# Output projection of a two-layer decoder trunk: six of eight row pairs computed as seven half-size products

### Which function is being tuned?

```python
for l in range(2):
    xn = rmsnorm(x, norm_mix[l])
    ...
    merged = g[:, :, 0] * br_a + g[:, :, 1] * br_b + g[:, :, 2] * br_c + g[:, :, 3] * br_d
    x = x + merged @ w_o[l]                     # the output projection, 2048 x 2048
    h, st = causal_dwconv(rmsnorm(x, norm_ffn[l]) @ ffn_up[l], past_ffn[l], ffn_dw[l])
    h_g, h_v = jnp.split(h, 2, axis=-1)
    x = x + (jax.nn.silu(h_g) * h_v) @ ffn_down[l]
y = rmsnorm(x, norm_final)
```

### Which lines change?

In each layer the first two pairs (four rows) of the output projection stay row by row; pairs 2 to 7 go through `seven`, with PSUM banks 0 to 3 and 4 to 7 in turn. The operand sums (`ox`, and the difference written over half of the merged rows) are made by VectorE between and after the four plain rows. The residual rows have six buffers instead of four. For a pair, VectorE first adds the squares of the two rows before, then takes the partial sums; ScalarE makes the first copy of a pair ahead of the stores of the rows before. The norm sums move from behind the first row of the up-projection to behind the second (q) and third (p). The declarations of the semaphores and the row numbers modulo 6 in other places are left out of the diff.

```diff
-    XR = [fv(STO, T), fv(STO + T, T), ACC[0], ACC[1]]
+    XR = [fv(STO, T), fv(STO + T, T), ACC[0], ACC[1], ACC[2], ACC[3]]
...
+    OPLAIN = 2
+    OXO = [MIXO + 2240 + 256 * i for i in range(9)] + [MIXO + 5088 + 256 * i for i in range(15)]
+    U2O, U3O = fv(SWO + 1536, 512), fv(SWO + 2048, 512)
...
-        return 8 if w[0] in ("P", "U") else 11
+        return 8 if w[0] in ("P", "U", "O") else 11
...
+        if w[0] == "O" and w[3] == OPLAIN:
+            return None
...
-        def norm_sums(st, o):
-            ps = qslot("r", st)
-            e.wait_ge(s.dve_done, at["ss", st, "q"])
-            P.done(e.matmul(ps[:, 0:512], ONES, ss(st, o, o + 512), start=True, stop=True), "q", "r", st)
+        def norm_sums(st, o, halves="qp"):
+            if "q" in halves:
+                ps = qslot("r", st)
+                e.wait_ge(s.dve_done, at["ss", st, "q"])
+                P.done(e.matmul(ps[:, 0:512], ONES, ss(st, o, o + 512), start=True, stop=True), "q", "r", st)
+            if "p" not in halves:
...
+                    if late == 5:
+                        e.wait_ge(s.dve_done, at["ox", w[1]])
...
-                if late in (1, 3):
-                    e.wait_ge(s.dve_done, at["xd" if late == 1 else "xf3", w[1]])
+                if late in (1, 3, 5):
+                    e.wait_ge(s.dve_done, at[{1: "xd", 3: "xf3", 5: "xo3"}[late], w[1]])
...
-            for m in range(2, 16):
+            def out_seven(p):
+
+                w = ("O", l, 0, p)
+                v = raw(w)
+                b = 4 * (p % 2)
+
+                def ends(x):
+                    t = PQ[b + 3] if x else qslot("h", w, bank=b + 3)
+                    for k in range(16):
+                        i = e.matmul(t[:, 81 * x:81 * x + 81], v[:, x, k, :], mg(k)[:, 1024:T], start=k == 0,
+                                     stop=k == 15)
+                    if x:
+                        P.done(i, "h", w)
+
+                seven(w, (b + 1, b, b + 2), lambda k: mg(k)[:, 0:512], lambda k: mg(8 + k)[:, 0:512],
+                      lambda k: mg(8 + k)[:, 512:1024], lambda k: ox(0, k), lambda k: ox(1, k),
+                      lambda k: mg(k)[:, 512:1024], lambda k: ox(2, k), ends, late=5 if p == OPLAIN else 0)
+                at["wuse", w] = P.n
+
+            for m in range(2, 2 * OPLAIN):
                 w = ("O", l, 0, m // 2)
                 landed(w)
                 first(("wo", l, m), 0, 16, lambda k: raw(w)[:, m % 2, k, :], lambda k, a, b: mg(k)[:, a:b])
                 rest(("wo", l, m), 0, 16, lambda k: raw(w)[:, m % 2, k, :], lambda k, a, b: mg(k)[:, a:b])
                 at["wuse", w] = P.n
+            for p in range(OPLAIN, 8):
+                out_seven(p)
...
-                    if g == 0:
-                        norm_sums(st, 0)
+                    if g == 1:
+                        norm_sums(st, 0, "q")
+                    if g == 2:
+                        norm_sums(st, 0, "p")
...
-            for m in range(16):
-                b_ = m % 4
+
+            def gained(m, ph):
+                a, b = (0, 512) if ph == "q" else (512, T)
+                e.wait_ge(s.dve_done, at["x1", l, m, ph])
+                g = PRM[:, O_NF + 16 * l + m:O_NF + 16 * l + m + 1]
+                A.done(act(out=XG[:, m, PRE + a:PRE + b], in_=XR[m % 6][:, a:b], func=AF.Copy, scale=g),
+                       "xg", fst, ph, m)
+
+            def squared(m, ph):
+                a, b = (0, 512) if ph == "q" else (512, T)
+                if m >= 3:
+                    e.wait_ge(s.dve_done, at["ssadd", fst, ph, m - 2])
+                dst = SIG[m % 2][:, a:b] if m else ss(fst, a, b)
+                A.done(act(out=dst, in_=XR[m % 6][:, a:b], func=AF.Square), "sq", fst, ph, m)
+
+            def stored(m):
+                XS[m % 6].by([e.dma_start(out=x1_d[m], in_=XR[m % 6])], "xs", l, m)
+
+            def row_out(m):
                 for ph in "qp":
-                    a, b = (0, 512) if ph == "q" else (512, T)
-                    e.wait_ge(s.dve_done, at["x1", l, m, ph])
-                    g = PRM[:, O_NF + 16 * l + m:O_NF + 16 * l + m + 1]
-                    A.done(act(out=XG[:, m, PRE + a:PRE + b], in_=XR[b_][:, a:b], func=AF.Copy, scale=g),
-                           "xg", fst, ph, m)
-                    if m >= 3:
-                        e.wait_ge(s.dve_done, at["ssadd", fst, ph, m - 2])
-                    dst = SIG[m % 2][:, a:b] if m else ss(fst, a, b)
-                    A.done(act(out=dst, in_=XR[b_][:, a:b], func=AF.Square), "sq", fst, ph, m)
-                XS[b_].by([e.dma_start(out=x1_d[m], in_=XR[b_])], "xs", l, m)
+                    gained(m, ph)
+                    squared(m, ph)
+
+            def row_kept(m):
+                e.wait_ge(s.dve_done, at["x1", l, m, "p"])
+                stored(m)
...
+                    rstd(fst, 0, "q")
+                    rstd(fst, 0, "p")
                     e.wait_ge(s.dve_done, at["hb0", l])
-                    rstd(fst, 0)
-                    for i in range(4):
+                    for i in range(6):
...
-            def squares(m, sq):
-                for ph in "qp":
+                        e.wait_ge(s.xr_landed[m % 6], at["xr", l, m])
+                    tt(XR[m % 6][:, a:b_], src, XR[m % 6][:, a:b_], ADD, "x1", l, m, ph)
+
+            def squares(m, sq, halves="qp"):
+                for ph in halves:
                     a, b_ = (0, 512) if ph == "q" else (512, T)
                     e.wait_ge(s.act_done, at["sq", fst, ph, m])
                     own()
@@ -1770,11 +1851,65 @@
                     tt(d, d, sq[:, a:b_], ADD, "ssadd", fst, ph, m)
                     at["ss", fst, ph] = D.n
 
-            for m in range(16):
+            def out_sums(k):
+                lo, hi = mg(k), mg(8 + k)
+                own()
+                tt(ox(0, k), lo[:, 512:1024], lo[:, 0:512], SUB)
+                own()
+                tt(ox(1, k), hi[:, 512:1024], ox(0, k), SUB)
+                own()
+                tt(ox(2, k), hi[:, 0:512], ox(1, k), SUB, "ox", l)
+
+            def residual_pair(p):
+                w = ("O", l, 0, p)
+                m = 2 * p
+                base = (STO, ACO, ACO + 2 * T)[p % 3]
+                rows = fv(base, 2 * T).rearrange("p (x t) -> p x t", x=2)
+                if p > OPLAIN:
+                    squares(m - 2, SIG[0])
+                squares(m - 1, SIG[1])
+                for i in range(2):
+                    e.wait_ge(s.xr_landed[(m + i) % 6], at["xr", l, m + i])
+                e.wait_ge(s.act_done, at["u3", w])
+                kept = fv(SWO + 1536, 1024).rearrange("p (x t) -> p x t", x=2)
+                tt(rows[:, :, 512:1024], rows[:, :, 512:1024], kept, ADD, "u23", w)
+                own()
+                tt(rows[:, 1, 512:1024], pq("C", w), rows[:, 1, 512:1024], ADD, "c22", w)
+                if p < 7:
+                    weights_123(("O", l, 0, p + 1))
+                e.wait_ge(s.pe_done, at["h", w])
+                tt(rows[:, :, 1024:T], pq("h", w)[:, 0:162].rearrange("p (x t) -> p x t", x=2), rows[:, :, 1024:T],
+                   ADD, "x1", l, m + 1, "p")
+                free_q("h", w)
+                e.wait_ge(s.pe_done, at["m4", w])
+                tt(rows[:, :, 0:512], PSt[:, 4 * (p % 2):4 * (p % 2) + 2, :], rows[:, :, 0:512], ADD, "x1", l, m, "q")
+                at["x1", l, m + 1, "q"] = D.n
+                free_q("A", w)
+                free_q("B", w)
+                e.wait_ge(s.pe_done, at["m3", w])
+                tt(rows[:, 0, 512:1024], pq("C", w), rows[:, 0, 512:1024], ADD, "x1", l, m, "p")
+                free_q("C", w)
+                if p < 7:
+                    weights_4(("O", l, 0, p + 1))
+
+            for m in range(2 * OPLAIN):
                 residual(m)
                 if m > 1:
                     squares(m - 1, SIG[(m - 1) % 2])
-            squares(15, SIG[1])
+                if m < 2 * OPLAIN - 1:
+                    for k in range(3 * m, min(3 * m + 3, 8)):
+                        out_sums(k)
+                if m == 2 * OPLAIN - 2:
+                    weights_123(("O", l, 0, OPLAIN))
+                    weights_4(("O", l, 0, OPLAIN))
+            own()
+            for k in range(8):
+                tt(mg(k)[:, 512:1024], mg(k)[:, 512:1024], mg(8 + k)[:, 512:1024], SUB, "xo3", l)
+            for p in range(OPLAIN, 8):
+                residual_pair(p)
+            for ph in "qp":
+                squares(14, SIG[0], ph)
+                squares(15, SIG[1], ph)
...
-                if m >= 4:
-                    e.wait_ge(s.xs_landed[m % 4], at["xs", l, m - 4])
-                    e.wait_ge(s.act_done, at["sq", "f%d" % l, "p", m - 4])
+                if m >= 6:
+                    e.wait_ge(s.xs_landed[m % 6], at["xs", l, m - 6])
+                    e.wait_ge(s.act_done, at["sq", "f%d" % l, "p", m - 6])
...
+            x_again(4)
+            x_again(5)
             e.wait_ge(s.pe_done, at["b1", l, 23])
```

(61 more changed lines are left out.)

### Where does the old version spend its time?

How to read it: one execution, slowest core, us unless ns; L and a number is a source line. 1 busy time by engine, 2 the same in 40 slices (tenths; PEclk the granted TensorE clock), 3 DMA queues, 4 the chain that set the end, 5 groups by cost and what they waited for, 6 DMA issues and landing times.

```text
span 3811.2 us, 64012 instructions; the slowest of 8 cores (3802.0 to 3811.2 us)
## 1 busy us (share of the span) xinstructions
PE 3687.8 (97%) x23523; PEld 1848.2 (48%) x23953; DVE 2530.5 (66%) x3167; ACT 1240.4 (33%) x2089; POOL 149.0 (4%) x279
## 2 busy tenths in 40 slices
PE   7999999999999999999999999999999999999998
PEld 3444454544444455544444444545444444445544
DVE  5988745444688836886579895454437886478825
ACT  3212322223355403554322222222233552055502
POOL 0000000000000000000000000000000000000000
PEclk9999999999999999999999999999999999999999
DMA  9425244447544485445773334443484445754464
GB/s 226 89 53 91 36 90 79 74 78 192 127 83 82 105 201 125 84 81 134 188 156 74 62 56 72 81 79 74 98 222 83 84 79 141 190 101 87 78 165 129
DMA packets 89183, 412.56 MB, mean 108 GB/s; under 512 B 9904, under 2 KB 25520, under 8 KB 62512
## 3 DMA queue, kind: packets, MB, share of 16 engines
q0 software_dynamic: 40624, 272.91, 39.5%
q1 hardware_dynamic: 27936, 83.66, 7.0%
q10 hardware_dynamic: 20320, 51.87, 3.7%
HBM read 620.38 MB, written 60.91 MB: 179 GB/s over the span
## 4 chain that ended last, share of the span: by engine, by line
PE 79%; DVE 13%; issue 5%; DMA 1%; ACT 1%; SPq 0%; DVEq 0%; ACTq 0%
PE PS L570 41%; PE PS L383 11%; PE PS L374 11%; DVE AR L1346 7%; DVE AR L1343 5%; PE PS L384 2%; PE PS L668 2%; PE PS L662 2%; PE PS L476 2%; PE PS L638 1%; PE PS L738 1%; PE PS L832 1%; DMA AR<-xp 1%; PE PS L760 1%; PE PS L656 0%
## 5 line engine op out<-in xcount | busy, mean ns | idle before, releaser
L570 PE MATMUL PS<-AR 128*128 128x512 bf16 x8461 | 1889.9, 379 | 50.4 <-DVE AR L1343 31.9
L570 PEld LDWEIGHTS PS<-AR 128*128 128x128 bf16 x8715 | 840.3, 98 | 1041.7 <-issue 60.3
L1343 DVE TENSOR_TENSOR AR<-AR 128x512 bf16<-128x512 bf16 (+14 forms) x1261 | 1013.5, 827 | 326.3 <-ACT AR L1102 204.8
L1343 DVE TENSOR_TENSOR AR<-PS,AR 128x512 f32<-128x512 f32 (+10 forms) x840 | 577.2, 702 | 825.6 <-ACT AR L1102 301.3
L1346 DVE SCALAR_TENSOR_TENSOR AR<-AR 128x1137 f32<-128x1137 f32 (+6 forms) x954 | 928.4, 1013 | 86.0 <-ACT AR L1177 39.3
L383 PE MATMUL PS<-AR 128*128 128x512 bf16 x2587 | 695.2, 382 | 7.9 <-DVE AR L1365 3.1
L374 PE MATMUL PS<-AR 128*128 128x512 bf16 x2532 | 598.6, 384 | 36.8 <-DVE AR L1365 18.5
L384 PE MATMUL PS<-AR 128*128 128x81 bf16 (+2 forms) x2672 | 535.6, 201 | 4.6
L383 PEld LDWEIGHTS PS<-AR 128*128 128x128 bf16 x2672 | 260.9, 98 | 330.3 <-issue 16.0
L374 PEld LDWEIGHTS PS<-AR 128*128 128x128 bf16 x2608 | 247.8, 99 | 325.9 <-issue 43.7
L1177 ACT ACTIVATE AR<-AR 128x1137 f32<-128x1137 f32 x176 | 219.1, 1245 | 186.7 <-DVE AR L1343 178.0
(11 more groups left out here) (145 smaller groups left out, 1648.6 us busy)
## 6 DMA issues: line engine op xcount, KB each, us to landing
AR<-wb POOLq DMA_DIRECT2D x152, 1024.0 KB, 7.7
AR<-wb POOLq DMA_DIRECT2D x22, 2048.0 KB, 16.5
x_d<-AR ACTq DMA_DIRECT2D x80, 552.5 KB, 11.3
AR<-x_d SPq DMA_DIRECT2D x80, 552.5 KB, 5.7
AR<-wd POOLq DMA_DIRECT2D x24, 1408.0 KB, 13.0
AR<-wr POOLq DMA_DIRECT2D x48, 256.0 KB, 5.6
AR<-x SPq DMA_DIRECT2D x16, 552.5 KB, 6.8
AR<-wd POOLq DMA_DIRECT2D x8, 896.0 KB, 9.0
```

The source lines that it names most:

```text
L570: i = e.matmul(ps, lhs(k), rhs(k), start=fresh and k == 0, stop=k == n - 1, skip_group_check=True)
L1343: return D.done(e.tensor_tensor(out=out, in0=in0, in1=in1, op=op), *name)
```

### What were the times without the change?

| what | value |
|---|---|
| median of 3 runs | 3821.83 us (3821.35 to 3827.25) |
| the profiled execution's own time | 3812.75 us |
| its span, slowest core | 3811.2 us |
| busy, TensorE matmul | 3687.8 us, 97% |
| busy, VectorE | 2530.5 us, 66% |
| busy, ScalarE | 1240.4 us, 33% |
| granted TensorE clock, mean of a core | 0.994 to 0.996 |

### What did the forecast say?

The prediction took TensorE to bound the kernel in the output projection. 20.9 us of gain, less 3.6 us of waits inside pairs and 1 us for the first pairs, made 16 us less: 3805 us, range 3798 to 3814 us.

### Faster or slower?

The edit hardly moved the run time (-0.36%).

Median of 7 runs each: 3810.31 us against 3821.35 us, 11 us less. The ratio is 0.9964 with the interval [0.9952, 0.9977], that is 14 us less, with 9 to 18 us inside the interval, of the 20.9 us that TensorE's own work was to become shorter.

A forecast was written before the change was run, and what follows sets the result against it.

The forecast's parts named there:

- Gain of TensorE's work: Output projection: six pairs in each of two layers go from 15.01 to 13.27 us, 20.9 us less.
- Waits inside the pairs: Output projection: TensorE's last product waits for VectorE's squares and third copy, 0.2 to 0.4 us a pair, 3.6 us summed.
- The first seven-product pair: Output projection: operand sums, eight of which start only behind the last plain row, cost about 0.5 us per layer.
- Late rows: Output projection: rows or weights 2.4 us late in each of twelve pairs would give about 3830 us; held for unlikely.
- Later norm sums: Up-projection: cost about nothing, since VectorE next waits for the fourth row anyway.
- The sum: Whole kernel: 16 us less, about 3805 us; chances 0.87 faster by over 0.2%, 0.10 within, 0.03 slower.

The follow-up runs named there:

- light rows: Against the changed kernel, residual rows are loaded, stored and loaded again for the down-projection's first half with 512 of 1105 columns; one execution took 3799.45 us.
- c22 ahead: Against the changed kernel, VectorE adds the PSUM bank to a pair's second residual row before the addition of ScalarE's copies; the traced execution took 3801.76 us.

### Why 14 us came of 20.9, and where the prediction was right or wrong

The main cause: some 20.9 us of TensorE's work did go, and much of it came back as TensorE's waits inside the same stage. In the changed kernel's trace they add up to 15.4 us on the mean core over both layers: 4.9 us ahead of the first seven-product pair (2.47 us a layer), 4.8 us within and between the pairs (2.38 us a layer), 4.0 us ahead of the last product (2.01 us a layer), and 1.7 us of products at half the granted clock behind the longer of these waits. The two stages became 5.3 us shorter in that execution, near 20.9 - 15.4 = 5.5 us. A second trace of the same kernel had 14.5 us of them, with stages 6.2 us shorter. Two of VectorE's orders made the first two waits: it took the fourth plain row's first half out of PSUM behind the weight sums of the next pair, and it added ScalarE's copies to a pair's rows ahead of the PSUM bank that the pair's last product needs. With both orders turned and the residual rows' transfers cut to 46%, the stages were 17.7 us shorter and the kernel took 0.9933 of the time before, with some of that from lighter transfers outside the stage.

The timed executions gave 14 us (9 to 18) and not 5.3 us. The two traced ones are not typical: that of the kernel before took 3812.75 us, less than any of its seven timed ones (3819.11 us and more), and that of the changed kernel, 3810.98 us, is the slowest of the five behind the ratio. How large the waits were in the executions without a trace is not known.

- Gain of TensorE's work, forecast 12 x 1.74 = 20.9 us: right. With VectorE's addition of a PSUM bank to the second row put ahead of the addition of ScalarE's copies, pairs took 13.27 us, the figure read from the up-projection. In the kernel with both orders turned and light rows, the shortening of the stages and the waits left in them make 20.8 us.
- Waits inside the pairs, forecast 0.2 to 0.4 us a pair and 3.6 us in all: 4.8 us in ten periods, or 0.48 us each, a little above. The mechanism was nearly the one named. The last product did wait behind ScalarE's third copy, but not for the squares that VectorE adds before it takes the copy: on core 7 they were done 0.2 us before the copy came. It waited for VectorE's 1.23 us addition of the copies, which came before the 0.69 us addition that frees the bank; this order alone costs 0.33 us in every pair. Turning the two additions removed it and brought the excess from 2.38 to 0.64 us a layer; the rest is mostly a copy of ScalarE that comes late.
- The first seven-product pair, forecast about 0.5 us a layer for the operand differences: this term was mis-sized, 2.47 us a layer instead, and by a mechanism that the sum did not have. All 2.47 us stood ahead of the pair's first product and were a PSUM bank: VectorE made three weight sums before it emptied the fourth plain row's first half, whose bank that product needs. With that half taken out ahead of the weight sums, the wait there vanished, and 0.57 us for the operand differences came to light ahead of a later product, close to the forecast for them. The busy share of VectorE (83 of 126 us) gives no hint of it; the order of its work does.
- Late rows, "six row buffers instead of four leave the loads about a pair of slack, so I hold that for unlikely": wrong as a judgement, though not by enough for the kernel to become slower. The DMA share was forecast at 0.87 and was 0.86 to 0.92 over 880 to 995 us, where it had been 0.78 to 0.84. The bytes per second hardly rose (194 to 212 GB/s, before 203 to 207). Single transfers took longer: on core 7 the store whose buffer the last rows need took 18.5 us to land and the load behind it 20.8 us, together 39.3 us of the some 41 us (three pairs) in which a buffer comes round, and the last addition came 5.4 us late. In the kernel before, the medians were 8.8 and 7.0 us on core 6. With 54% of the rows' bytes left out, all waits for rows vanished. The Trainium skill says in "DMA: Bandwidth & Descriptors", section "Issuing engines are not separate DMA queues", that transfers started by any engine run on the same 16 DMA engines and interleave. The trace agrees: when only the rows, which the queues of ScalarE and SyncE move, were made lighter, the unchanged weights of GpSimd's queue landed in 9.6 us in place of 13.8 us (medians of core 7).
- Later norm sums, forecast about nothing: right. TensorE's wait of 1.3 us in the first rows of the up-projection is the same as before on every core and in both layers.
- The sum, 16 us less and 3805 us: the direction held, 3810.31 us lies in the range, 5 us above the likeliest, and the ratio gives 14 us. In the traced execution 10.8 us more came back than the sum has: the bank (3.9 us more than reckoned), the last product with its late rows (4.0 us a core), the clock behind the waits (1.7 us) and the pairs (1.2 us); the bank, the late rows and the clock had no term at all. That the time is only 2 to 5 us off in spite of this is in part luck.

What stays open: with both orders turned, VectorE's waits for rows came to 1.9 us a core in one execution and 7.6 us in another, and the ratio was 0.9973, no better than the changed kernel's within the intervals. What makes the transfers slower in one execution than in the next was not found. Nor was it found why the second of two stores issued right behind each other sometimes holds ScalarE's queue for over 2 us; halving the bytes did not stop it.

### What carries over to other kernels?

When a change makes the bounding engine's work shorter, list for its first new unit every PSUM bank that it takes and the instruction that empties it, in the order of the engine that does so: a bank behind 8 us of other work cost 2.5 us here, with VectorE busy two thirds of the time. Within a unit, put first the operation that the bounding engine needs next; swapping two additions was worth 0.33 us in each pair. A stage at a DMA share of 0.8 should be costed with longer landing times than it shows when it is to become shorter: here those of stores went from some 9 to 14 us. And two traces are two executions: the times of these two differ by 1.8 us, those of the timed runs by 14 us.

### What did the runs show of the hardware?

- Landing times grew much faster than the rate. In the stage of layer 0, stores of a 552.5 KB row landed in 7.5 to 10.4 us by the median of a core before (12.3 to 15.6 us at most) and in 12.5 to 16.1 us after (17.6 to 25.1 us at most), while a core's rate from 880 to 995 us stayed at 194 to 212 GB/s and the DMA share rose from a range of 0.78 to 0.84 over the cores to one of 0.86 to 0.92.
- The issue of a store from ScalarE's queue took at most 0.36 us in all 252 traced in the two stages before, where stores stand apart. The changed kernel issues the stores of a pair's two rows together: 73 of 253 issues took over 0.45 us, up to 2.16 us, each of them right behind another store (within 0.1 us). With light rows it was 77 of 243, up to 2.5 us.
- The granted clock fell to 0.50 behind all 19 waits of TensorE of 3.1 us and more in the four traces of the changed kernel and of the one with both orders turned, and eight matmuls then took up to 3.57 us in place of 1.89 us. Behind shorter waits it fell at times: behind 2 of the 16 waits of 2.5 us ahead of the first pair in one trace of the changed kernel and 5 of 16 in the other. Over the two and those with one order turned (c22 ahead) or light rows, these were 15 of 32 in layer 0 and none of 32 in layer 1, where eight of them lasted 2.8 us; so the length of such a wait alone did not decide. Why the layers differ was not found.
- TensorE reached the same 13.27 us a pair in the output projection as in the up-projection as soon as nothing was late, although VectorE was busy for 78 to 79 us of 115 beside it (43 to 45 us before), so that work had no cost of its own.
